# A decoder step on one core: heads of the expert programs, the first token table and the sampled tile's routing are reordered

## The chip, the cores and the metric

The kernel runs on one core of a Trainium2 chip. The metric is the device time of one execution in microseconds (us); the time before is the median of three runs. The trace is of one further execution, taken by the hardware profiler. TensorE's clock has two levels, 1.2 and 2.4 GHz; the profile gives the granted clock of a stretch as a share of the upper one (0.50 and 1.00).

## The reference, cut to what matters

One layer of a hybrid decoder is computed for a prompt of 1024 tokens and a sampled group of 64 tokens (8 sequences of 8). After the mixers, the part around the change is:

```python
x   = x + gate1 * (mixed @ w_out)
h2  = rms_norm(x, norm2_g) * (1.0 + scale2) + shift2
pg  = softmax(h2 @ rg_w + rg_b)                   # 4 groups, the best one is taken
pe  = softmax(el of that group)                   # 4 experts in it, the best two are taken
hid = silu(h2 @ wg[e]) * (h2 @ wu[e])             # 16 experts, 1024 -> 256
moe = sum over the two experts of gate * (hid @ wd[e])
y   = rms_norm(x + gate2 * moe, final_g)
```

All data are 32-bit floats. The outputs also hold keys, values and states, which the change does not touch.

## The kernel before

The work runs as a row of phases: front projections, gated MLP, attention, sampled attention, RWKV, then `project_and_experts` (the phase of the change), then `combine`. Each phase gives each engine a program of its own, with waits on semaphores between them. The order of each program is written out by hand.

**Out projection and routing.** The tokens are nine tiles: 0 to 7 of the prompt (128 rows), and the sampled tile, number `NT` = 8 (64 rows). For each, PE multiplies the mixed rows by `w_out` (`product`, L2533, and for tile 8 `product_sampled`, L2546). VectorE (DVE) applies gate and residual (`add_product`, L2865 to L2870), then, with ScalarE's sum of squares and root (`stats`, L2750 and L2753), the norm (`scale`, L2876 to L2882, and `offset`, L2889), which gives h2. A DMA stores h2 to memory (`h2_rows`; tile 6 by SP at L2356, tiles 7 and 8 by ScalarE's `store_h2`, L2769). PE transposes h2 (`turn_h2`, L2556), ScalarE copies the transposed tile to `ht` (`evacuate`, L2758), PE multiplies by the router's weights in four column groups (`route`, L2567), ScalarE copies (`keep_groups`, L2764), PE adds the groups (`add`, L2576), and DVE adds the bias (`keep_logits`, L2894) and picks group and experts in 18 small steps (`pick`, L2900 to L2914).

**Two sets of units.** The chosen (token, expert) pairs are packed into units of 64 rows, each with one expert. Eight first units come from tiles 0 to 5 alone: their counts (L2604), a chain of small DVE steps (L2946 to L2988) and a table product of 48 small matmul records (`table_early`, L2612) give the token numbers of each unit, which DVE copies to `token_a` (L2997). The late units come from all nine tiles, after tile 8 is picked.

**Experts.** A round is two units. GpSimd gathers 128 rows of h2 (L2483), PE transposes them (`turn`, L2635), DVE copies the result (`keep_x`, L3016). For each unit PE computes gate and up (`gate_up`, L2647), ScalarE applies silu (`front`, L2794), DVE copies the other half (`up`, L3021), PE transposes both (`turn_hidden`, L2657), DVE multiplies (`keep_hidden`, L3026 and L3028), PE computes the down product (`down`, L2666), and ScalarE copies it and issues its store (`back`, L2799 and L2802). SP loads the weights ahead into two buffers: 2 MB of gate and up weights for a unit in four DMAs (`load_w1`, L2380) and 1 MB of down weights (`load_wd`, L2398), each when the buffer's last user is done; it leaves a load out where a unit has the same expert as the one before it.

**What sets the order around the change.** The buffers' semaphores count from a first increment that stands for "free at the start". PE gives those of `turned`, `gu_half`, `gu_done` and `down_done` (L2625 to L2628) after `add(NT - 2)`, and DVE gives those of `x_kept`, `upped`, `hid_kept` and `hid_turned` after `offset(NT)`. GpSimd waits for `turned` before the first gather, and SP waits for `gu_half` before the first weights. PE's program waits for the eight table inputs (`early_hot`) before it begins the sampled tile's product, and goes on with the product in two parts, with the transposes of tile 6 between. After that PE does `turn(0)`, `route(NT - 1)`, `turn_h2(NT)`, `gate_up(0)`, `add(NT - 1)`, `route(NT)`, `gate_up(1)`, `add(NT)`, and then waits for `logits_kept` of tile 8 (`NT + 2`) before `turn_hidden(0)`, as both use one bank of PSUM. ScalarE does `evacuate(NT - 2)` ahead of `stats(NT - 1)`. DVE does `scale(NT)` and `offset(NT)`, then `keep_x(0)`, two picks, `up(0)`, `up(1)` and `keep_logits(NT)`.

The expert weights go into the buffer `mT`, which the products no longer read once GpSimd has copied tile 8 from it (`staged`); the down weights lie where `w_out` lay, and SP waits for the sampled tile's product (`product_done`) before it loads them.

Of the kernel before, what the change touches and what calls it, by code (L numbers as in the profile page):

```python
# [16 lines left out]
ALU = mybir.AluOpType  # L17
# [3 lines left out]
P = 128  # L21
D = 1024
KT = D // P
# [3 lines left out]
NT = SEQ // P  # L27
# [12 lines left out]
UNIT = 64  # L40
# [89 lines left out]
def bc(ap, axis, n):  # L130

    return ap.unsqueeze(axis).to_broadcast([*ap.shape[:axis], n, *ap.shape[axis:]])
# [2099 lines left out]
def project_and_experts(nc, T, keep, mod_rows, h2_rows, slot_rows):  # L2232
# [31 lines left out]
    with Phase(nc, "oe") as ph:  # L2264
# [72 lines left out]
        with ph.block() as block:  # L2337
# [182 lines left out]

            @block.tensor
            def _(pe):

                def product(n, u, half, ks=range(KT), in_place=False):
                    lo = half * 512
# [82 lines left out]
                def table_early():  # L2608
# [4 lines left out]
                                                    start=(at == 0), stop=(at == JA - 1), skip_group_check=True)  # L2613
                    last.then_inc(s["early_tabled"], 1)

                table_early()
                product_sampled(NT, 0, range(0, 4))
                turn_h2(NT - 2, 0)
                product_sampled(NT, 0, range(4, KT))
                pe.wait_ge(s["early_tokens"], 1)  # L2620
                route(NT - 2)
                turn_h2(NT - 1, 1)
                add(NT - 2)

                last = None  # L2625
                pe.sem_inc(s["turned"], 1)
                pe.sem_inc(s["gu_half"], 2)
                pe.sem_inc(s["gu_done"], 2)  # L2628
                pe.sem_inc(s["down_done"], 2)

                def turn(r):
                    pe.wait_ge(s["gathered"], r * 16 + 16)
# [34 lines left out]
                                                    start=(k == 0), stop=(k == FK - 1))  # L2667
                    final.then_inc(s["down_done"], 1)

                pe.wait_ge(s["ht_kept"], NT + 1)  # L2670
                turn(0)
                route(NT - 1)
                pe.wait_ge(s["x_kept"], 2)
                turn_h2(NT, 0)
                pe.wait_ge(s["gated_done"], NT + 2)
                gate_up(0, 0, 0)
                add(NT - 1)
                route(NT)
                gate_up(1, 1, 0)
                add(NT)  # L2680
                pe.wait_ge(s["logits_kept"], NT + 2)
                turn_hidden(0, 0)
# [56 lines left out]
            @block.scalar  # L2739
            def _(act):  # L2740
                act.dma_start(g[:, :], T["norm2_g"].to_broadcast([P, D])).then_inc(s["r_loaded"], 16)
                act.dma_start(br[:, 0:NGR], T["router_g_b"].to_broadcast([P, NGR])).then_inc(s["mod_loaded"], 16)
                act.dma_start(br[:, NGR:], T["router_e_b"].to_broadcast([P, NE])).then_inc(s["mod_loaded"], 16)
                act.sem_inc(s["ht_kept"], 1)
                act.sem_inc(s["groups_kept"], 1)

                def stats(n):
                    m, u = rows_of(n), n % 2
                    act.wait_ge(s["x1_done"], n + 1)
                    nc.scalar.activation(gated[0:m, u, :], x1[0:m, n, :], ACT.Square,  # L2750
                                         accum_out=ss[0:m, u:u + 1]).then_inc(s["sq_done"], 1)
                    act.wait_ge(s["ms_done"], n + 1)
                    nc.scalar.activation(rt[0:m, u:u + 1], ms[0:m, u:u + 1], ACT.Sqrt).then_inc(s["rt_done"], 1)  # L2753

                def evacuate(n):
                    m = rows_of(n)
                    act.wait_ge(s["h2_turned"], n + 1)
                    nc.scalar.activation(ht[:, :, 0:m], ps_x[:, :, 0:m], ACT.Copy).then_inc(s["ht_kept"], 1)  # L2758

                def keep_groups(n):  # L2760
                    m = rows_of(n)
                    act.wait_ge(s["in_groups"], n + 1)
                    act.wait_ge(s["routed"], n + 1)
                    nc.scalar.activation(by_group[:, 0:m], ps_r[:, 0:m], ACT.Copy).then_inc(s["groups_kept"], 1)  # L2764

                def store_h2(n):
                    m = rows_of(n)
                    act.wait_ge(s["h2_done"], n + 1)
                    act.dma_start(h2_rows[n * P:n * P + m, :], h2[0:m, n % 2, :]).then_inc(h2_stored[n % 2], 16)  # L2769

                stats(0)
                for n in range(FIRST_TILES):
                    evacuate(n)
                    keep_groups(n)
                    stats(n + 1)
                evacuate(NT - 2)
                stats(NT - 1)
                keep_groups(NT - 2)
                evacuate(NT - 1)
                store_h2(NT - 1)  # L2780
                stats(NT)
                keep_groups(NT - 1)
                evacuate(NT)

                last = None
                act.sem_inc(s["y_kept"], 2)
                act.sem_inc(s["gated"], 2)
                for u in range(2):
                    act.sem_inc(stored[u], 32)

                def front(i, u, r):
                    act.wait_ge(s["gu_done"], i + 3)
                    act.wait_ge(s["hid_turned"], i + 1)
                    nc.scalar.activation(hid[0:UNIT, u, :], ps_g[0:UNIT, u, 0:DE], ACT.Silu).then_inc(s["gated"], 1)  # L2794

                def back(i, u, r):
                    act.wait_ge(s["down_done"], i + 3)
                    act.wait_ge(stored[u], r * 32 + 32)
                    nc.scalar.activation(y[:, u, :], ps_y[:, u, :], ACT.Copy).then_inc(s["y_kept"], 1)  # L2799
                    act.wait_ge(s["y_kept"], i + 3)  # L2800
                    for x_, rows in enumerate(HALVES):
                        act.dma_start(slot_rows[bass.ds(unit_of(u, r, last) * UNIT, UNIT), x_ * (D // 2):(x_ + 1) * (D // 2)],  # L2802
                                      y[rows, u, :]).then_inc(stored[u], 16)

                def both(r):
                    for u in range(2):
                        back(r * 2 + u, u, r)
                        front(r * 2 + u + 2, u, r + 1)

                front(0, 0, 0)  # L2810
                keep_groups(NT)
                store_h2(NT)
                front(1, 1, 0)
                for r in range(ER - 1):
                    both(r)
                last = last_round(act)
                both(ER - 1)
                rounds(act, last, both)
                back(last * 2, 0, last)
                back(last * 2 + 1, 1, last)  # L2820
                act.wait_ge(s["exp_ready"], 2)
                nc.scalar.activation(gl[:, :, :], gl[:, :, :], ACT.Exp).then_inc(s["exped"], 1)
                nc.scalar.activation(de[:, :], de[:, :], ACT.Exp).then_inc(s["exped"], 1)
                for u in range(2):
                    wait_apart(act, stored[u], last * 32 + 64, s["all_stored"])

            @block.vector
            def _(dve):
# [5 lines left out]
                    dve.wait_ge(did, count[0])  # L2834

                dve.sem_inc(s["gated_done"], 2)
                for u in range(2):
                    dve.sem_inc(h2_stored[u], 16)
                dve.sem_inc(s["logits_kept"], 1)
# [56 lines left out]
                def pick(n):  # L2896
# [16 lines left out]
                    for c in range(2):  # L2913
                        step(V.tensor_tensor(chosen[0:m, 2 * n + c, :].rearrange("p (g e) -> p g e", e=EG), bc(pick_g[0:m, :], 2, EG),  # L2914
                                             bc(picks[0:m, c, :], 1, NGR), ALU.mult))

                add_product(0)
                scale(0)
# [83 lines left out]
                offset(NT - 1)  # L3002
                add_product(NT)
                keep_logits(NT - 2)
                scale(NT)
                offset(NT)

                dve.sem_inc(s["x_kept"], 1)
                dve.sem_inc(s["upped"], 2)
                dve.sem_inc(s["hid_kept"], 1)  # L3010
                dve.sem_inc(s["hid_turned"], 2)

                def keep_x(r):
                    dve.wait_ge(s["turned"], r + 2)
                    dve.wait_ge(s["gu_done"], r * 2 + 2)
                    nc.vector.tensor_copy(xt, ps_x[:, :, :]).then_inc(s["x_kept"], 1)  # L3016

                def up(i, u):
                    dve.wait_ge(s["gu_done"], i + 3)
                    dve.wait_ge(s["hid_turned"], i + 1)  # L3020
                    nc.vector.tensor_copy(hid[UNIT:P, u, :], ps_g[UNIT:P, u, 0:DE]).then_inc(s["upped"], 1)  # L3021

                def keep_hidden(i):
                    dve.wait_ge(s["hid_turned"], i + 3)
                    dve.wait_ge(s["down_done"], i + 2)
                    nc.vector.tensor_copy(hid_T, ps_h[:, :, 0:UNIT]).then_inc(s["half_kept"], 1)  # L3026
                    dve.wait_ge(s["half_kept"], i + 1)
                    nc.vector.tensor_tensor(hid_T, hid_T, ps_h[:, :, UNIT:P], ALU.mult).then_inc(s["hid_kept"], 1)  # L3028

                keep_x(0)  # L3030
                pick(NT - 2)
                keep_logits(NT - 1)
                pick(NT - 1)
                up(0, 0)
                up(1, 1)
                keep_logits(NT)
                keep_hidden(0)
# [309 lines left out]
```

## Time and profile before

| what | us |
|---|---|
| median of three runs (lowest, highest) | 1394.44 (1389.33, 1401.13) |
| the profiled execution, its own time | 1400.14 |
| its span, first to last instruction | 1398.5 |
| from the span's start to the end of tile 7's product | 1004.0 |
| from there to the first `turn_hidden` | 43.4 |
| from there to the end of the expert rounds | 292.6 |
| `combine` | 58.5 |

Starts are in us from the span's start. PE is TensorE's matmuls, PEld its weight loads, DVE VectorE, ACT ScalarE, POOL GpSimd, SP SyncE; a q behind an engine (SPq) is its instruction queue, where DMAs are issued. A matmul of 32-bit floats appears as more than one record, so counts are of records. L numbers are lines of the kernel before. PEclk is the granted clock of TensorE.

### The profile page before, as it was taken

To read this page: it belongs to the slowest core of one execution; us is meant where nothing else is said; L and a number is where in the kernel's file an instruction comes from. 1 tells how busy PE (TensorE), PEld (TensorE's weight loads), DVE (VectorE), ACT (ScalarE), POOL (GpSimd) and SP (SyncE) were. 2 spreads that over 40 slices of the span, in tenths; PEclk is the share of its full clock that TensorE was granted. 3 is DMA by queue.
4 is the path that set the end of the run, shared out by engine and by line. 5 is a ranking of instruction groups with operands and counts; after the bars stand their busy time and mean duration, and the time that the engine had idled before them with its cause. 6 is when DMAs were issued, how large, how long until landed. Compare 5 with 4: busy or idle time off the path is not lost. (4 is left out here: it accounts for less than half of the span.)

```text
span 1398.5 us, 28899 instructions
## 1 busy us (share of the span) xinstructions
PE 1239.4 (89%) x10977; PEld 763.0 (55%) x10977; DVE 627.0 (45%) x1178; ACT 415.1 (30%) x855; POOL 173.8 (12%) x376
## 2 busy tenths in 40 slices
PE   5899999999999788899879997899969889999964
PEld 2554466565666565455568897344444445555421
DVE  4300615464554545465645655255756222222237
ACT  3200216565566465341213232011021111111123
POOL 0100102112121332200000000400000101011040
PEclk9899999999999999899989999899979999999987
DMA  9300304101100597465310000800069999877685
GB/s 359 131 0 0 116 16 136 47 1 47 32 16 17 191 404 281 130 209 196 110 34 15 4 4 5 257 40 30 31 248 384 365 345 362 302 255 285 235 295 183
DMA packets 93348, 213.93 MB, mean 153 GB/s; under 512 B 19083, under 2 KB 42130, under 8 KB 87091
## 3 DMA queue, kind: packets, MB, share of 16 engines
q1 hardware_dynamic: 74484, 162.55, 32.8%
q0 software_dynamic: 11376, 37.50, 7.4%
q10 hardware_dynamic: 7376, 12.34, 2.6%
q8 instruction: 77, 1.26, 0.4%
q14 instruction: 35, 0.29, 0.1%
HBM read 185.03 MB, written 27.31 MB: 152 GB/s over the span
## 5 line engine op out<-in xcount | busy, mean ns | idle before, releaser
L2647 PE MATMUL oe_ps_o<-all_mT,all_hT 128*64 128x256 f32 x1344 | 159.8, 389 | 9.7 <-DMA all_mT<-in_exp_wu 9.4
L1739 PE MATMUL at_ps_p<-all_hT,mix_at_w 128*128 128x363 f32 (+1 forms) x384 | 128.1, 476 | 0.0
L2647 PEld LDWEIGHTS oe_ps_o<-all_mT,all_hT 128*64 128x64 f32 x1344 | 94.0, 139 | 62.1 <-DMA all_mT<-in_exp_wu 14.1
L1739 PEld LDWEIGHTS at_ps_p<-all_hT,mix_at_w 128*128 128x128 f32 x384 | 69.0, 189 | 52.6 <-issue 18.7
L1904 DVE TENSOR_TENSOR_SCAN mix_v_g<-mix_v_g 128x1024 f32<-128x1024 f32 (+3 forms) x32 | 46.9, 1485 | 102.7 <-ACT at_A L1850 75.4
L365 PE MATMUL fr_big<-all_mT,all_hT 128*128 128x256 f32 (+1 forms) x256 | 85.3, 498 | 3.0 <-DVE all_hT L418 3.0
L2666 PE MATMUL oe_ps_o<-all_hT 128*64 128x512 f32 x336 | 82.0, 609 | 4.8 <-DMA all_hT<-in_exp_wd 2.4
L2533 PE MATMUL oe_ps_o<-all_hT,oe_m_t 128*128 128x512 f32 x192 | 86.1, 598 | 0.0
L600 PE MATMUL rp_ps<-all_hT,kv_rp_w 128*128 128x384 f32 (+1 forms) x240 | 78.0, 480 | 0.8 <-PEq L1974 0.8
L365 PEld LDWEIGHTS fr_big<-all_mT,all_hT 128*128 128x128 f32 x256 | 50.4, 197 | 37.4 <-issue 33.4
L3021 DVE COPY all_hT<-oe_ps_o 64x256 f32<-64x256 f32 x42 | 17.9, 427 | 118.0 <-PE oe_ps_o L2647 117.7
L600 PEld LDWEIGHTS rp_ps<-all_hT,kv_rp_w 128*128 128x128 f32 x240 | 45.1, 193 | 37.6 <-issue 12.9
L2794 ACT ACTIVATE all_hT<-oe_ps_o 64x256 f32<-64x256 f32 x42 | 15.9, 378 | 158.6 <-PE oe_ps_o L2647 158.6
L1850 ACT ACTIVATE at_A<-at_ps_z,at_bias 128x512 f32<-128x512 f32 (+3 forms) x96 | 57.0, 593 | 0.0
L1860 ACT ACTIVATE rwkv_R<-at_ps_a 128x512 f32<-128x512 f32 (+3 forms) x96 | 42.7, 497 | 47.9 <-PE at_ps_a L1777 46.9
L2533 PEld LDWEIGHTS oe_ps_o<-all_hT,oe_m_t 128*128 128x128 f32 x192 | 35.2, 190 | 39.0 <-issue 38.8
L1904 DVE TENSOR_TENSOR_SCAN rwkv_g<-rwkv_g 128x896 f32<-128x896 f32 (+3 forms) x32 | 38.8, 1229 | 39.6 <-POOL at_A L1717 20.0
L2799 ACT ACTIVATE all_hT<-oe_ps_o 128x512 f32<-128x512 f32 x42 | 25.1, 597 | 99.1 <-PE oe_ps_o L2666 99.1
L1789 PE MATMUL at_ps_o<-rwkv_R,mix_v_sb 128*64 128x128 f32 x576 | 41.2, 280 | 8.8 <-ACT rwkv_R L1860 8.8
L989 PE MATMUL rc_bank<-rc_pw 64*64 64x64 f32 x1176 | 43.3, 220 | 5.9 <-issue 2.2
L989 PEld LDWEIGHTS rc_bank<-rc_pw 64*64 64x64 f32 x1176 | 39.0, 135 | 9.1 <-issue 5.1
L1777 PEld LDWEIGHTS at_ps_a<-all_ident,at_A 128*128 128x128 f32 x288 | 34.3, 140 | 16.3 <-issue 11.1
(510 smaller groups left out, 2148.7 us busy)
## 6 DMA issues: line engine op xcount, KB each, us to landing
all_mT<-in_exp_wg SPq DMA_DIRECT2D x48, 512.0 KB, 7.0
all_mT<-in_exp_wu SPq DMA_DIRECT2D x48, 512.0 KB, 8.5
all_hT<-in_exp_wd SPq DMA_DIRECT2D x24, 1024.0 KB, 10.0
sa_v<-in_cache_v POOLq DMA_DIRECT2D x64, 256.0 KB, 5.9
rp_w_mod<-in_w_mod SPq DMA_DIRECT2D x16, 1024.0 KB, 4.9
slot_rows<-all_hT ACTq DMA_DIRECT2D x84, 128.0 KB, 6.1
rwkv_R<-in_cache_k SPq DMA_DIRECT2D x32, 256.0 KB, 5.5
rwkv_B<-in_cache_k SPq DMA_DIRECT2D x32, 256.0 KB, 6.0
```

The lines of the kernel that those rows point to most:

```text
L365: last = nc.tensor.matmul(bank(i)[:, 0:hi - lo], hT[:, k, n * P:(n + 1) * P], wv[:, k, lo:hi], start=(k == 0), stop=(k == KT - 1))
L600: last = nc.tensor.matmul(ps[:, i % SLOTS, 0:hi - lo], w[:, n % 2, k, :], hT[:, k, lo:hi], start=(k == 0), stop=(k == KT - 1))
L989: return nc.tensor.matmul(out, lhsT, rhs, start=start, stop=stop, skip_group_check=True)
L1739: last = nc.tensor.matmul(third(j, x_, c), w[:, x_, k, :], hT[:, k, lo:hi], start=(k == 0), stop=(k == KT - 1), skip_group_check=True)
L1777: last = nc.tensor.transpose(ps[:, at:at + P], A[:, n % 2, h, s_ * P:(s_ + 1) * P], ident[:, :])
L1789: last = nc.tensor.matmul(ps_o[rows, t % GROUP * P:t % GROUP * P + P], v_sb[:, s_, col:col + HD], a_T[:, i % 2 * 2 + h, at:at + P], start= ...
L1850: nc.scalar.activation(A[:, n % 2, h, lo:hi], z, ACT.Sigmoid, bias=bias[:, head:head + 1]).then_inc(g["z_read"], 1)
L1860: nc.scalar.activation(a_T[:, i % 2 * 2 + h, 0:size], ps_a[:, item % 2, 0:size], ACT.Copy).then_inc(g["at_kept"], 1)
L1904: V.tensor_tensor_scan(f[:, ::-1], f[:, ::-1], f[:, ::-1], 1.0, ALU.mult, ALU.min).then_inc(g["scanned"], 1)
L2533: last = nc.tensor.matmul(ps_o[:, u, lo:lo + 512], rows, w[:, k, lo:lo + 512], start=(k == 0), stop=(k == KT - 1))
L2647: final = nc.tensor.matmul(ps_g[rows, u, 0:DE], xt[:, k, HALVES[u]], w1[:, u, x_, k, :], start=(k == 0), stop=(k == KT - 1))
L2666: final = nc.tensor.matmul(ps_y[rows, u, :], hid_T[:, k, :], wd[:, u, k, x_ * (D // 2):(x_ + 1) * (D // 2)], start=(k == 0), stop=(k == FK ...
```

## The change

PE's and DVE's first increments move to the heads of their programs. The sampled tile's product begins ahead of the table: three of its eight steps, the table, two steps, the transposes of tile 6, three steps. Tile 7 is routed ahead of `turn(0)`; the sampled tile is turned behind `gate_up(0)` and routed behind `gate_up(1)`. ScalarE takes `stats(NT - 1)` ahead of `evacuate(NT - 2)`, and `evacuate(NT)` behind the first `front`. DVE copies the first gathered rows (`keep_x(0)`) ahead of the sampled tile's norm, and `up(0)` stands between the two picks. No computation is added or left out.

```diff
             def _(pe):
+                pe.sem_inc(s["turned"], 1)
+                pe.sem_inc(s["gu_half"], 2)
+                pe.sem_inc(s["gu_done"], 2)
+                pe.sem_inc(s["down_done"], 2)
...
+                product_sampled(NT, 0, range(0, 3))
                 table_early()
-                product_sampled(NT, 0, range(0, 4))
+                product_sampled(NT, 0, range(3, 5))
                 turn_h2(NT - 2, 0)
-                product_sampled(NT, 0, range(4, KT))
+                product_sampled(NT, 0, range(5, KT))
                 pe.wait_ge(s["early_tokens"], 1)
                 route(NT - 2)
                 turn_h2(NT - 1, 1)
                 add(NT - 2)
 
                 last = None
-                pe.sem_inc(s["turned"], 1)
-                pe.sem_inc(s["gu_half"], 2)
-                pe.sem_inc(s["gu_done"], 2)
-                pe.sem_inc(s["down_done"], 2)
...
-                pe.wait_ge(s["ht_kept"], NT + 1)
+                route(NT - 1)
                 turn(0)
-                route(NT - 1)
-                pe.wait_ge(s["x_kept"], 2)
-                turn_h2(NT, 0)
                 pe.wait_ge(s["gated_done"], NT + 2)
                 gate_up(0, 0, 0)
+                turn_h2(NT, 0)
                 add(NT - 1)
+                gate_up(1, 1, 0)
                 route(NT)
-                gate_up(1, 1, 0)
                 add(NT)
...
+                stats(NT - 1)
                 evacuate(NT - 2)
-                stats(NT - 1)
                 keep_groups(NT - 2)
                 evacuate(NT - 1)
                 store_h2(NT - 1)
                 stats(NT)
                 keep_groups(NT - 1)
-                evacuate(NT)
...
                 front(0, 0, 0)
+                evacuate(NT)
+                front(1, 1, 0)
                 keep_groups(NT)
                 store_h2(NT)
-                front(1, 1, 0)
...
                 dve.sem_inc(s["gated_done"], 2)
+                dve.sem_inc(s["x_kept"], 1)
+                dve.sem_inc(s["upped"], 2)
+                dve.sem_inc(s["hid_kept"], 1)
+                dve.sem_inc(s["hid_turned"], 2)
...
                 keep_logits(NT - 2)
+                keep_x(0)
                 scale(NT)
                 offset(NT)
-
-                dve.sem_inc(s["x_kept"], 1)
-                dve.sem_inc(s["upped"], 2)
-                dve.sem_inc(s["hid_kept"], 1)
-                dve.sem_inc(s["hid_turned"], 2)
...
-                keep_x(0)
                 pick(NT - 2)
+                up(0, 0)
                 keep_logits(NT - 1)
                 pick(NT - 1)
-                up(0, 0)
                 up(1, 1)
                 keep_logits(NT)
```

The definitions of `keep_x`, `up` and `keep_hidden` only move up in DVE's program.

## Rows read from the trace of the kernel before

**Rows 1.** Stretches: length, busy PE, PEld, DVE, ACT, POOL, granted clock, DMA, GB/s.
```profile
1022.90:1031.60 8.70, 0.01 (x1) 0.04 (x1) 4.19 (x6) 2.23 (x4) 1.97 (x2) 0.52 0.90 300
1031.60:1047.40 15.80, 14.05 (x116) 9.53 (x116) 8.59 (x39) 3.14 (x6) 0.98 (x1) 0.72 0.93 345
1047.40:1340.00 292.60, 270.46 (x1936) 145.88 (x1936) 82.70 (x197) 41.69 (x85) 24.54 (x53) 0.99 0.86 316
```

**Rows 2.** The chain that ended last, between the projection and the first rounds.
```profile
1022.87 8.63 DMA oe_g<-h_rows,oe_token_a
...
1036.35 5.63 PE oe_ps_o L2647 x32
...
1047.20 0.18 DVE all_logits L2894
...
1047.42 0.51 PE oe_ps L2657 x2
...
1341.79 5.29 DMA all_mT<-slot_rows,all_slots
```

**Rows 3.** DMAs in order of time: SP's queue, then GpSimd's first gather.
```profile
1011.66 0.32 SPq L2356 DMA_DIRECT2D h_rows<-oe_h  x1
1023.38 0.34 SPq L2380 DMA_DIRECT2D all_mT<-in_exp_wg  x1
...
1022.87 1.03 POOL L2483 DMA_INDIRECT oe_g<-h_rows,oe_token_a  x1 [33.40 <-issue]
```

**Rows 4.** VectorE in order of time, from the first table to the last pick.
```profile
1010.26 0.16 DVE L2997 CAST oe_token_a<-oe_ps 128x4 uint32<-128x4 f32 x1 [0.83 <-PE oe_ps L2612]
1012.73 1.23 DVE L2870 TENSOR_TENSOR all_x<-all_x,oe_gated 128x1024 f32<-128x1024 f32 x1
1018.40 0.15 DVE L2876 TENSOR_SCALAR oe_ms<-oe_ss 128x1 f32<-128x1 f32 x1 [4.35 <-ACT oe_gated L2750]
1021.48 1.38 DVE L2865 TENSOR_TENSOR oe_gated<-oe_ps_o,oe_gate_s 64x512 f32<-64x512 f32 x2
1025.33 0.14 DVE L2876 TENSOR_SCALAR oe_ms<-oe_ss 64x1 f32<-64x1 f32 x1 [1.01 <-ACT oe_gated L2750]
1027.25 1.22 DVE L2889 TENSOR_TENSOR oe_h<-oe_h,oe_shift_s 64x1024 f32<-64x1024 f32 x1
1033.57 1.23 DVE L3016 COPY all_hT<-oe_ps_x 128x1024 f32<-128x1024 f32 x1 [5.11 <-PE oe_ps_x L2635]
1042.42 0.18 DVE L2894 TENSOR_TENSOR all_logits<-oe_ps,oe_br 128x20 f32<-128x20 f32 x1 [3.99 <-PE oe_ps L2576]
1046.40 0.77 DVE L3021 COPY all_hT<-oe_ps_o 64x256 f32<-64x256 f32 x2
```

**Rows 5.** TensorE in order of time, same stretch and the first full-clock gate_up.
```profile
1007.49 2.73 PE L2612 MATMUL oe_ps<-oe_unit_token,oe_row_hot 128*64 128x4 f32 x48 [3.45 <-DVEq L2994]
1016.13 3.65 PE L2546 MATMUL oe_ps_o<-all_hT,oe_m_t 128*64 128x512 f32 x16
1019.71 0.64 PE L2567 MATMUL oe_ps<-oe_ht,oe_wr 128*32 128x128 f32 x16
1021.62 1.09 PE L2556 MATMUL oe_ps_x<-all_ident,oe_h 128*128 128x128 f32 x8 [1.27 <-DVE oe_h L2889]
1031.59 1.94 PE L2635 MATMUL oe_ps_x<-all_ident,oe_g 128*128 128x128 f32 x8 [8.74 <-DMA oe_g<-h_rows,oe_token_a]
1051.06 3.67 PE L2647 MATMUL oe_ps_o<-all_mT,all_hT 128*64 128x256 f32 x32
```

**Rows 6.** ScalarE in order of time: tile 6's copy and tile 7's squares.
```profile
1016.23 1.03 ACT L2758 ACTIVATE oe_ht<-oe_ps_x 128x1024 f32<-128x1024 f32 x1 [8.31 <-PE oe_ps_x L2556]
1017.15 1.05 ACT L2750 ACTIVATE oe_gated<-all_x 128x1024 f32<-128x1024 f32 x1
```

**Rows 7.** Two stretches between changes of the granted clock, columns as in rows 1.
```profile
1006.30:1013.00 6.70, 5.51 (x56) 3.56 (x58) 5.28 (x11) 0.20 (x1) 0.00 (x0) 0.50 0.08 34
1023.40:1040.30 16.90, 8.02 (x52) 5.60 (x54) 7.99 (x24) 3.88 (x7) 2.45 (x3) 0.50 0.99 370
```

More of the change, by code:

```diff
@@ L2915, in pick, with keep_x, up, keep_hidden @@
                                              bc(picks[0:m, c, :], 1, NGR), ALU.mult))
+                def keep_x(r):
+                    dve.wait_ge(s["turned"], r + 2)
+                    dve.wait_ge(s["gu_done"], r * 2 + 2)
+                    nc.vector.tensor_copy(xt, ps_x[:, :, :]).then_inc(s["x_kept"], 1)
+                def up(i, u):
+                    dve.wait_ge(s["gu_done"], i + 3)
+                    dve.wait_ge(s["hid_turned"], i + 1)
+                    nc.vector.tensor_copy(hid[UNIT:P, u, :], ps_g[UNIT:P, u, 0:DE]).then_inc(s["upped"], 1)
+                def keep_hidden(i):
+                    dve.wait_ge(s["hid_turned"], i + 3)
+                    dve.wait_ge(s["down_done"], i + 2)
+                    nc.vector.tensor_copy(hid_T, ps_h[:, :, 0:UNIT]).then_inc(s["half_kept"], 1)
+                    dve.wait_ge(s["half_kept"], i + 1)
+                    nc.vector.tensor_tensor(hid_T, hid_T, ps_h[:, :, UNIT:P], ALU.mult).then_inc(s["hid_kept"], 1)
                 add_product(0)
@@ L3004, in _ @@
                 keep_logits(NT - 2)
+                keep_x(0)
                 scale(NT)
                 offset(NT)
-                dve.sem_inc(s["x_kept"], 1)
-                dve.sem_inc(s["upped"], 2)
-                dve.sem_inc(s["hid_kept"], 1)
-                dve.sem_inc(s["hid_turned"], 2)
[L3013 to L3028, printed above, removed]
-                keep_x(0)
                 pick(NT - 2)
+                up(0, 0)
                 keep_logits(NT - 1)
                 pick(NT - 1)
-                up(0, 0)
                 up(1, 1)
```

## The prediction

> **What bounds the kernel now.** I read the page's chain first, to find where waits that are not plain matmul work stand, then the stretches of the phase that the diff touches, and then each engine in order of time from 1004 to 1062 us. In the long expert stretch PE is busy for 270.46 of 292.60 us at clock 0.99 while the DMAs carry 316 GB/s [rows 1]: matmuls and weight loads nearly balance there, and the diff alters nothing in those rounds. Ahead of them stands a hole. From 1022.90 to 1031.60 PE does nothing (0.01 us), and the DMAs are 0.90 busy [rows 1]. The chain says why: the first gather takes 8.63 us, and it was issued at 1022.87 [rows 2, 3], although the token numbers that it needs were written at 1010.26 [rows 4]. GpSimd waited for the first increment of `turned`, which PE's program gives after `add(6)`. SP waited in the same way: tile 6's store goes out at 1011.66 and the first weights only at 1023.38 [rows 3]. After the hole the first `turn_hidden` starts at 1047.42, straight after DVE's last `keep_logits` at 1047.20 [rows 2]. So three things set this stretch: when the gather starts, when DVE gets the gathered rows, and DVE's row of picks behind that.
>
> **Part 1, the table inside the product.** PE is idle for 3.45 us before the table, and the table waits for DVE [rows 5]. Three of the eight steps now fill this gap. The second half of the product (four steps, 16 records) took 3.65 us at full clock [rows 5], so three steps cost 3.65 x 3/4 = 2.7 us: 1004.0 to 1006.7. The table still starts at 1007.49 and ends at 1010.2, so the token numbers stay at 1010.26. Five steps are left behind it, at most 5 x 0.91 x 2 = 9.1 us at half clock, and with tile 6's transposes (1.09, or twice that) they end between 1015.9 and 1021.5. Gain of this part by itself: nothing on DVE's path, since DVE reaches the sampled tile's product no earlier than 1018.3 (below); in the slow case it loses 3 us.
>
> **Part 2, ScalarE's order.** Tile 7's residual sum ends at 1012.73 + 1.23 = 1013.96, but its norm begins at 1018.40, after a wait of 4.35 us for ScalarE [rows 4], which copied tile 6 first, from 1016.23 [rows 6]. Squares start to norm took 1018.40 - 1017.15 = 1.25 us [rows 4, 6]. In the new order the norm begins at 1013.96 + 1.25 = 1015.2, 3.2 us earlier. Norm to end of offset is 1028.47 - 1025.33 = 3.14 us on tile 8, its end being 1027.25 + 1.22 [rows 4], so tile 7's h2 is ready at about 1018.3 instead of 1021.5. The price: tile 6's copy moves to 1015.7, and its routing to 1016.7, which nobody needs before tile 7's.
>
> **Part 3, the increments at the heads.** Eight increments at the heads run while both engines still wait for this phase's inputs; I cost them at nothing. The first gather moves from 1022.87 to 1010.45, by 12.4 us. It is queued on GpSimd before the fill of zeros and blocks nothing that is due. The first weights move from 1023.38 to just behind tile 6's store, 1012.3: 11 us. The gather's own time: 8.63 us beside weights that began 0.5 us after it [rows 2, 3]; two later gathers with no weights took 5.29 [rows 2]. I take the larger, as weights follow by 2 us here too: rows in place at 1019.2, between 1016 and 1021. The first two units' weights are 4 MB, with the gather and one store 5 MB; at the stretches' 300 to 345 GB/s [rows 1] they take 15 to 17 us, until 1027 to 1029. `gate_up(1)` needs the last quarter at about 1030. This is hidden with 1 to 3 us to spare.
>
> **Part 4, the sampled tile routed between units.** PE turns tile 7 from 1018.3 (1.09), ScalarE copies it (1.03), PE routes it (0.64), and `turn(0)` starts at 1021.2: later than the gather's end. It costs 1.0 us at full clock, 1.94 at half [rows 5]. DVE has meanwhile added tile 8, 1018.3 to 1021.0 (2.64, from 1021.48 to the end at 1024.12), and copies the gathered rows (1.23): 1023.5 at full clock. Then come tile 8's norm and offset, 3.14, to 1026.7. From there the order is pick, `up`, `keep_logits`, pick, `up`, `keep_logits`. A `keep_logits` with its pick is 1046.40 - 1042.42 = 3.98 us, of which 0.18 the first; an `up` is 0.77 / 2 = 0.39, with its gap 0.43 [rows 4]. Sum: 3.8 + 0.43 + 3.98 + 0.43 + 0.2 = 8.8 us, and `turn_hidden(0)` starts at 1035.5 instead of 1047.42: **11.9 us earlier**. PE's work lies beside this: `gate_up(0)` 1023.6 to 1027.3 at 3.67 [rows 5], tile 8's transposes and `add(7)` to 1028.6, `gate_up(1)` to 1032.3, `route(8)` and `add(8)` to 1033.3, all before DVE needs them. ScalarE's silu and copies fall into its idle time. If all of that ran at half clock, the units would take 7.3 each, the second would end at 1041, and the start would be near 1041.5: 6 us gained instead of 11.9. That is the end on that side.
>
> **Part 5, the clock.** The granted clock is 0.50 in 1006.30 to 1013.00, after the idle gap, and again in 1023.40 to 1040.30, with PE busy for 8.02 of 16.90 us [rows 7]; it did not come back during the broken work after 1031.6 but during the unbroken `gate_up(0)`. The new order has two thin spots: the short pieces from 1016 to 1023, and 1032.3 to 1035.5, where PE waits for DVE. A fall in the first is mostly covered by DVE's picks. A fall in the second meets rounds that fill PE: the first `gate_up`, caught by it in part, took 5.63 [rows 2] against 3.67 [rows 5], 2.0 us lost; the same again with even chances is 1 us.
> The Trainium skill ("TensorE: Matmul & The Clock Gate", "What's actually happening") puts it so: the slow clock is the default, and "activity releases the throttle". Taken strictly this speaks against the change, since it thins PE's work twice; the sum would be 10 instead of 11. The rows agree that idle gaps come before both slow stretches.
>
> **The sum.** 11.9 - 1.0 = 10.9 us from the start of the rounds. Everything after that is released by PE's own progress (buffers, gathers, late table), so it moves with it. Against the profiled execution: 1400.14 - 10.9 = 1389.2. This execution lies 5.7 us above the median of the runs, 1394.44; on the median's scale the forecast is **1383.5 us**, 0.8% less.
>
> **The rivals.**
> *The gather is late.* SP's weights now run ahead of the need for them, and if the gather's rows are served behind all 5 MB, it ends at 1028 instead of 1019. `turn(0)` then starts 7 us later, and 4 us are left: 1390.5. For it: DMAs 0.90 busy while the first gather ran [rows 1]. Against: it took 8.63 us there although all these weights were issued while it ran, and it now starts first.
> The Trainium skill ("DMA: Bandwidth & Descriptors", "Issuing engines are not separate DMA queues") is the rule for this case: DMAs of GpSimd and SP share the same engines and interleave, so a queue of its own does not shield the gather. The row of 8.63 us has that sharing in it.
>
> *The lead is given back.* If the DMAs alone bound the rounds, with a fixed end of their own, the earlier start would be lost in later waits: 1394. For it: 316 GB/s over the whole stretch [rows 1]. Against: each load is itself released by a unit's `gate_up` or `down` on PE, so the weights start as much earlier as the units.
>
> *More than the forecast.* `gate_up(0)` runs at full clock now, and its successors' weights lead the rounds by 3 us more than before. If the first rounds wait for weights, those 3 us count as well: 1380.
>
> *Slower.* The clock falls in the thin spot at 1033 and stays at half through the first rounds, as it stayed down for 16.90 us before [rows 7]. A unit's `gate_up` alone then costs 3.67 more, its down product about 1.9 more: 5.6 a unit. From the third unit on this eats the whole gain; five units would cost 28: 1394.44 - 11.9 + 28 = 1410. Against: rounds are unbroken work, and 1047.40 to 1340.00 ran at 0.99.
>
> **How the numbers follow.** Forecast 0.68, late gather 0.13, given back 0.07, more 0.09, slower 0.03. The runs before spread over 12 us, so medians of a few runs leave some 4 us on either side; a measurement tells about 1%, 14 us, from no change. The forecast passes 14 us in about one of five, the "more" case in half: 0.68 x 0.2 + 0.09 x 0.5 = 0.18, and a little for a larger gain in the same direction: 0.22. Slower by over 1% is 0.03, the rest 0.75. The range reaches to the late gather above and beyond "more" below: 1375 to 1391.5.
>
> **What would show it.** In the changed profile: the first gather at about 1010.5 and the first weights at 1012; no PE gap near 8 us; tile 7's norm near 1015.2; `turn(0)` near 1021 with no wait for the gather; `turn_hidden(0)` near 1035.5 behind `keep_logits(8)`; the expert stretch still 292 us long. A gather that ends past 1022, a `gate_up(1)` that waits for weights or ends past 1035, or a longer expert stretch makes the forecast wrong.

## The result and the profile after

The changed kernel takes 1388.48 us in the median of 20 runs, the kernel before 1397.44 in 20 runs; the ratio is 0.9929, with a 95% interval of 0.9910 to 0.9948. Taken of before's median, that is 9.9 us less (7.3 to 12.6); the two medians themselves lie 9.0 apart. 10.9 had been forecast. More runs moved the median of before from 1394.44 to 1397.44, so the forecast of 1383.5, which stood on the lower one, lies 5 us under the measured time.

The profiled execution has a span of 1390.6 us, 7.9 less than before. Its parts don't all go the same way. The product of tile 7 ends 6.4 us later than before, at 1010.42 instead of 1004.04, after phases that the diff does not touch. From there on I count from this end. The first `turn_hidden` comes 30.6 us behind it, where it took 43.4. From that `turn_hidden` to the end of the last `down` it is 287.6 us, where it was 289.1 (the 292.6 us of the table ahead run on to 1340.0, past the last store). These two are called the stretch and the rounds below.

The stretch and the rounds of the changed kernel, as busy time by engine (columns as in [rows 1]):

```profile
1010.40:1041.00 30.60, 22.56 (x231) 13.21 (x230) 25.25 (x70) 8.14 (x16) 3.03 (x3) 1.00 0.75 284
1041.00:1329.00 288.00, 269.22 (x1936) 145.61 (x1936) 82.75 (x197) 39.90 (x82) 24.51 (x53) 0.99 0.86 319
```

DVE is busy for 25.25 of the 30.60 us and PE for 22.56. The empty 8.70 us of [rows 1] are gone, and the granted clock is 1.00 from end to end. The rounds have the PE time and the DMA rate that they had.

The chain that ended last, in the same stretch (start, length, what):

```profile
1022.73 1.24 DVE oe_h L2892
1024.01 1.11 PE oe_ps_x L2560 x8
1025.14 1.03 ACT oe_ht L2757
1026.22 0.64 PE oe_ps L2571 x16
1026.86 1.10 PE oe_ps_x L2636 x8
1027.99 1.23 DVE all_hT L2923
...
1031.04 1.22 DVE oe_h L2892
...
1035.92 0.43 DVE all_hT L2928
...
1040.82 0.18 DVE all_logits L2897
1041.04 0.50 PE oe_ps L2658 x2
```

No DMA stands in it, where the gather's 8.63 us stood [rows 2]. It runs as part 4 said: tile 7's h2, its transposes, ScalarE's copy, its routing, `turn(0)` (L2636), DVE's copy, the sampled tile's norm, a pick, `up`, a pick, `up`, `keep_logits`, `turn_hidden`.

The DMAs in order of time, SP's queue and then GpSimd's first gather, as in [rows 3]:

```profile
1017.21 0.32 SPq L2356 DMA_DIRECT2D h_rows<-oe_h  x1
1019.15 0.34 SPq L2380 DMA_DIRECT2D all_mT<-in_exp_wg  x1
...
1016.90 1.11 POOL L2483 DMA_INDIRECT oe_g<-h_rows,oe_token_a  x1 [21.05 <-issue]
```

Behind the product's end the gather starts at 6.5 instead of 18.8 us and the weights at 8.7 instead of 19.3: 12.3 and 10.6 earlier, where 12.4 and 11 were forecast. The weights come 1.9 us behind the store, not 0.6. The 12.3 is two misses that cancel: the token numbers stand 5.3 us behind the product instead of 6.2, but the gather goes out 1.0 us after they are written and not at once.

How long this gather took from issue to landing (the last number, us):

```profile
oe_g<-h_rows,oe_token_a POOLq DMA_INDIRECT x1, 6.0
```

The forecast had put 8.63 for it. So the rows are in place at 12.5 us behind the product, 3.9 before `turn(0)` starts.

DVE's norm of tile 7, and PE's table and first two `gate_up`, in order of time:

```profile
1020.79 0.15 DVE L2879 TENSOR_SCALAR oe_ms<-oe_ss 128x1 f32<-128x1 f32 x1 [1.20 <-ACT oe_gated L2749]
```

```profile
1013.90 1.57 PE L2616 MATMUL oe_ps<-oe_unit_token,oe_row_hot 128*64 128x4 f32 x48 [0.75 <-DVEq L3014]
...
1029.72 3.67 PE L2648 MATMUL oe_ps_o<-all_mT,all_hT 128*64 128x256 f32 x32 [1.77 <-ACTq L2785]
...
1037.35 1.95 PE L2648 MATMUL oe_ps_o<-all_mT,all_hT 128*64 128x256 f32 x16 [1.11 <-DMA all_mT<-in_exp_wu]
```

The norm stands 10.4 us behind the product, 14.4 before [rows 4], and DVE's wait for ScalarE fell from 4.35 to 1.20. The table took 1.57 instead of 2.73 us [rows 5]. Two small waits stand here that the forecast had not counted. `gate_up(0)` waits for ScalarE's own first increments, which the diff left behind `keep_groups(7)`, 0.5 us after the rows are copied. The second half of `gate_up(1)` waits 1.11 us for its weights, which the forecast had hidden; the prediction had named such a wait as a sign against itself.

### The profile page after: what moved, and what is told of

Its sections match the earlier page's. It is cut to its first block and busy times, and to the rows that moved or that the text cites. A ratio compares the mean times of both kernels' runs of the same rounds, so it can differ in the third digit from the quotient of the medians.

```text
span 1390.6 us, 28897 instructions
## 1 busy us (share of the span) xinstructions
PE 1236.7 (89%) x10977; PEld 763.3 (55%) x10977; DVE 627.2 (45%) x1178; ACT 414.4 (30%) x855; POOL 173.4 (12%) x376
## 5 line engine op out<-in xcount | busy, mean ns | idle before, releaser
L2648 PE MATMUL oe_ps_o<-all_mT,all_hT 128*64 128x256 f32 x1344 | 156.4, 383 | 11.6 <-DMA all_mT<-in_exp_wu 9.8
```

The costliest lines, as they stand in the source:

```text
L2648: final = nc.tensor.matmul(ps_g[rows, u, 0:DE], xt[:, k, HALVES[u]], w1[:, u, x_, k, :], start=(k == 0), stop=(k == KT - 1))
```

## The experiments

Stretch and rounds are read from PE's instructions in order of time, one profile for each number; the ratio is to runs of the kernel before taken beside it, all from the timed runs.

| kernel | stretch, us | rounds, us | ratio (95%) |
|---|---|---|---|
| before, three profiles | 43.4, 40.2, 42.3 | 289.1, 288.0, 287.1 | 1 |
| changed, three profiles | 30.6, 32.2, 30.6 | 287.6, 288.3, 286.1 | 0.9929 (0.9910 to 0.9948) |
| heads only | 37.5 | 288.8 | 0.9971 (0.9949 to 0.9994) |
| order only | 39.2 | 285.5 | 0.9990 (0.9968 to 1.0012) |
| copy first | 33.5 | 284.7 | 0.9946 (0.9922 to 0.9970) |
| table first | 32.3 | 287.5 | 0.9964 (0.9940 to 0.9988) |
| weights early | 30.6 | 286.0 | 0.9934 (0.9907 to 0.9962) |
| picks late | 28.5 | 287.7 | 0.9933 (0.9907 to 0.9960) |
| weights after gather | 35.3 | 284.9 | 0.9955 (0.9923 to 0.9986) |

**Heads only.** Is it the increments or the order? PE's and DVE's first increments go to the heads, and nothing else moves (cut; the comments name the lines that move along):

```diff
             def _(pe):
+                pe.sem_inc(s["turned"], 1)      # and gu_half, gu_done, down_done
...
                 dve.sem_inc(s["gated_done"], 2)
+                dve.sem_inc(s["x_kept"], 1)     # and upped, hid_kept, hid_turned
```

> Before, with PE's four and DVE's four first increments at the heads and nothing else moved. Stretch meant below: from the end of tile 7's product to the first turn_hidden, 43.4 us before and 30.6 after. My theory (gather, its copy and the picks set the stretch, each in part): first gather and weights start some 11 to 12 us earlier, but turn(0) now stands behind tile 7's h2 and copy, and DVE's copy of the rows behind tile 8's norm: stretch about 35.8, 7.6 us gained, ratio to before about 0.9945. Rival, the increments are the whole change: stretch 30.6 and ratio 0.991 to 0.995 as the full change. Rival, the lead is given back in the rounds: stretch short, rounds longer than 291 us by as much, ratio 1.00.

PE in order of time, from `turn(0)` on:

```profile
1021.63 1.95 PE L2635 MATMUL oe_ps_x<-all_ident,oe_g 128*128 128x128 f32 x8 [1.07 <-ACT oe_ht L2758]
1023.51 1.08 PE L2571 MATMUL oe_ps<-oe_ht,oe_wr 128*32 128x128 f32 x16
1027.37 0.71 PE L2560 MATMUL oe_ps_x<-all_ident,oe_h 64*128 64x64 f32 x8 [2.78 <-DVE all_hT L3016]
1028.63 5.00 PE L2647 MATMUL oe_ps_o<-all_mT,all_hT 128*64 128x256 f32 x32 [0.55 <-ACTq L2787]
```

`turn(0)` waits for ScalarE's copy and no longer for the gather, and then PE waits 2.78 us for DVE's copy of the rows, which stands behind the sampled tile's norm. The stretch is 37.5, near the 35.8 that were expected, and the ratio lies between none and the whole gain. The increments alone are not the change. `turn(0)` and `gate_up(0)` at 1.95 and 5.00 us ran at half clock, in whole or in part, which the expectation had not counted.

**Order only.** The changed kernel with one piece undone: PE's increments stand behind `add(6)` again, DVE's stay at the head (cut as above):

```diff
                 add(NT - 2)
 
                 last = None
+                pe.sem_inc(s["turned"], 1)      # and gu_half, gu_done, down_done, not at the head
```

> The changed kernel with PE's four first increments back behind add(6); DVE's stay at the head, since DVE's new order needs them there. My theory: add(6) comes about 3 us earlier than before, so gather and weights start 3 to 4 us earlier, and turn(0) waits for the gather: stretch about 39.5, 3.9 us gained, ratio to before about 0.997. Rival, order is worth nothing without the increments: 43.4, ratio 1.00. Rival, the order alone does it: 30.6.

PE in order of time, `turn(0)`:

```profile
1028.31 1.95 PE L2636 MATMUL oe_ps_x<-all_ident,oe_g 128*128 128x128 f32 x8 [7.06 <-DMA oe_g<-h_rows,oe_token_a]
```

PE stands for 7.06 us before the gather's rows, as before. The stretch is 39.2, as expected (39.5), and the time is not to be told from before's. The two halves need each other: 42.0 (mean of before) - 37.5 = 4.5 us for the increments, 2.8 for the order, 10.8 for both. The first two rest on one profile each, and before's own three lie 3.2 us apart, so only the direction is shown: each half leaves PE waiting where the other half would have helped (2.78 us for DVE's copy, 7.06 for the gather).

**Copy first.** ScalarE's old order in the changed kernel:

```diff
-                stats(NT - 1)
                 evacuate(NT - 2)
+                stats(NT - 1)
```

> The changed kernel with ScalarE's evacuate(6) again ahead of stats(7). My theory: tile 7's norm comes 3.2 us later and all of DVE's chain behind it: stretch 33.9 instead of 30.6, ratio to before 2.3 tenths of a per cent above the full change. Rival, weights or gather set the stretch: 30.6, no change.

DVE's norm of tile 7, then PE's two steps behind the table, `turn(0)` and `gate_up(0)`, in order of time:

```profile
1012.36 0.15 DVE L2879 TENSOR_SCALAR oe_ms<-oe_ss 128x1 f32<-128x1 f32 x1 [2.51 <-ACT oe_gated L2749]
```

```profile
1005.58 3.27 PE L2550 MATMUL oe_ps_o<-all_hT,oe_m_t 128*64 128x512 f32 x8
...
1019.09 1.97 PE L2636 MATMUL oe_ps_x<-all_ident,oe_g 128*128 128x128 f32 x8
1022.83 5.45 PE L2648 MATMUL oe_ps_o<-all_mT,all_hT 128*64 128x256 f32 x32 [1.77 <-ACTq L2785]
```

The stretch, 33.5, is the expected one, but not for the expected reason. The norm stands 11.7 us behind the product, 1.3 later than in the changed kernel and not 3.2. Tile 6 is transposed earlier now that three steps of the product run ahead of the table, and this takes most of its copy out of the way even in the old order. The 1.3 hangs on the clock too: it fell behind the table here, the two steps took 3.27 us instead of 1.92, and tile 6's transposes start 8.1 us behind the product instead of 6.7. At the changed kernel's times the copy would end at 8.9 us (transposes until 7.8, then 1.03), before tile 7's sum is there at 9.1; by this estimate ScalarE's order is worth nothing while the clock holds. The other 1.6 us are the half clock in `turn(0)` and the pieces beside it: the second profile of the changed kernel, whose clock fell in the same pieces, has 32.2, and 33.5 is 1.3 above it. Over time the two kernels can't be told apart (0.9946 against 0.9929, the intervals overlap).

**Table first.** The product again whole behind the table:

```diff
-                product_sampled(NT, 0, range(0, 3))
                 table_early()
-                product_sampled(NT, 0, range(3, 5))
+                product_sampled(NT, 0, range(0, 5))
```

> The changed kernel with the table again ahead of the whole sampled product. As forecast (part 1 worth nothing): stretch 30.6 to 31. By what the changed profile shows (table 1.57 us at full clock, 2.73 at half): PE idles 3.4 us, the clock falls, the table ends 1.2 us later and DVE's chain behind it about 0.9 later: stretch 31.5; and the granted clock reads 0.50 over the table. Over time 0.9 us can't be told.

PE in order of time, the table, the five steps behind it and the first `turn_hidden`:

```profile
1002.06 1.57 PE L2616 MATMUL oe_ps<-oe_unit_token,oe_row_hot 128*64 128x4 f32 x48 [3.46 <-DVEq L3013]
1003.48 6.19 PE L2550 MATMUL oe_ps_o<-all_hT,oe_m_t 128*64 128x512 f32 x20
...
1030.94 0.70 PE L2657 MATMUL oe_ps<-all_ident,all_hT 128*128 128x128 f32 x2 [2.07 <-DVE all_logits L2896]
```

Here the table ran at full clock although PE had idled for 3.46 us, so the expected lateness of the table was not seen. The clock fell behind it: five steps took 6.19 us, against 4.6 at the rate of [rows 5]. Then PE, not DVE, was the late one: `turn(0)` starts 18.1 us behind the product instead of 16.4, and the stretch is 1.7 longer. So the split is worth up to 1.7 us, in executions where the clock falls behind the gap. The time is 5.0 us under before (1.7 to 8.4), that of the full change 9.9 (7.3 to 12.6); the intervals overlap, and a part of this size can't be told over time.

**Weights early.** SP loads the first two units' weights ahead of tile 6's store, and ScalarE's first increments go to its head:

```diff
                 sp.wait_ge(s["early_known"], 1)
                 sp.wait_ge(s["staged"], N)
+                load_w1(0, 0)
+                load_w1(1, 0)
+                store_tile(NT - 2)
...
                 act.sem_inc(s["groups_kept"], 1)
+                act.sem_inc(s["y_kept"], 2)
+                act.sem_inc(s["gated"], 2)
```

> The changed kernel with two more moves: SP loads the first two units' weights ahead of tile 6's store (they wait for early_known and staged only, about 3.4 us after the end of tile 7's product, instead of 8.7), and ScalarE's first increments of gated and y_kept go to its head. Rival 'more than the forecast' (a lead of the weights counts in the rounds): the 5 us of lead show as shorter rounds, 2 to 5 us, ratio to before 0.990. My theory: the wait of 1.1 us for gate_up(1)'s weights and 0.4 of the wait ahead of gate_up(0) go, but DVE's picks still end at the same time, so the stretch stays at 30.6 and the rounds, whose loads are released by PE, at 285 to 289: no difference to the changed kernel, 0.993. If the gather suffers from weights that start before it: turn(0) later than 16.4 us after the product, stretch longer by that.

PE in order of time, both `gate_up`, the first `turn_hidden` and the first `down`:

```profile
1019.17 3.67 PE L2651 MATMUL oe_ps_o<-all_mT,all_hT 128*64 128x256 f32 x32 [1.47 <-issue]
...
1023.75 3.67 PE L2651 MATMUL oe_ps_o<-all_mT,all_hT 128*64 128x256 f32 x32
...
1030.79 0.51 PE L2661 MATMUL oe_ps<-all_ident,all_hT 128*128 128x128 f32 x2 [2.37 <-DVE all_logits L2900]
...
1032.15 3.56 PE L2670 MATMUL oe_ps_o<-all_hT 128*64 128x512 f32 x8
```

The weights start 10.2 us earlier (1.4 us ahead of the product's end, where I had expected 3.4 behind it), PE waits for no weights, and the stretch is 30.6 as it was: PE now waits 2.37 us for DVE instead. Behind that wait the first `down` (L2670) takes 3.56 us, at half clock in part, where the changed kernel's took 1.94. The rounds, 286.0, are inside the spread of the others. A lead of the weights by itself is worth nothing here. The gather from issue to landing:

```profile
oe_g<-h_rows,oe_token_a POOLq DMA_INDIRECT x1, 8.3
```

So weights that start ahead of the gather cost it 2.3 us against the 6.0 of the changed kernel. It still lands 1.6 us before `turn(0)`, which stands 16.4 us behind the product as before, and so the cost does not show in the stretch.

**Picks late.** On top of that, `pick(7)` and `pick(8)` go behind `keep_x(1)`, and the count of all tiles behind the second unit:

```diff
                 keep_logits(NT - 1)
-                pick(NT - 1)
                 up(1, 1)
                 keep_logits(NT)
                 keep_hidden(0)
                 keep_x(1)
+                pick(NT - 1)
+                keep_hidden(1)
+                up(2, 0)
                 pick(NT)
                 dve.sem_inc(s["chosen_all"], 1)
-                keep_hidden(1)
-                up(2, 0)
...
                 slot(0, 0)
-                count_all()
                 slot(0, 1)
+                count_all()
-                rank_all()
                 turn(2)
+                rank_all()
```

> The same as weights_early, and DVE's pick(7) and pick(8) behind keep_x(1), with the count of all tiles one unit later. My theory (DVE's picks are the last wait of the stretch): up(1) and keep_logits(8) follow gate_up(1) directly, about 28 us after the product, and turn_hidden(0) comes at 29 instead of 30.6; 1.5 us gained if the later count costs nothing in the rounds. Rival (PE's two gate_ups and the weights set it): 30.3 or more. Over time 1.5 us can't be told for sure.

PE in order of time, the first `turn_hidden` and a later `gate_up`:

```profile
1034.29 0.50 PE L2661 MATMUL oe_ps<-all_ident,all_hT 128*128 128x128 f32 x2 [0.26 <-DVE all_logits L2900]
...
1056.23 3.67 PE L2651 MATMUL oe_ps_o<-all_mT,all_hT 128*64 128x256 f32 x32 [1.98 <-issue]
```

The stretch is 28.5: DVE's picks were its last wait. But PE waits 1.98 us ahead of the fifth unit's `gate_up` instead, and over time there is no difference to the changed kernel. No version here beats it.

**Weights after gather.** What does the early start of the weights cost the gather?

```diff
+                sp.wait_ge(s["gathered"], 16)
                 load_w1(0, 0)
                 load_w1(1, 0)
```

> The changed kernel, but SP waits for the first gather to land before the first weights. It measures what the weights cost the gather: if the engines are shared evenly, the gather alone lands in about 5.3 us instead of its time beside weights (under 9.9, as turn(0) did not wait). My theory: the gather is not late in the changed kernel, so turn(0) does not move (16.4 after the product); the weights start some 3 us later and PE waits for gate_up(1)'s: up(1) ends about 2 to 3 us after DVE's pick, stretch 32.5 to 33.5. Rival, the gather is late in the changed kernel: turn(0) comes earlier here.

SP's queue, the gather from issue to landing, and PE in order of time:

```profile
1018.11 0.35 SPq L2380 DMA_DIRECT2D all_mT<-in_exp_wg  x1
```

```profile
oe_g<-h_rows,oe_token_a POOLq DMA_INDIRECT x1, 5.3
```

```profile
1021.33 1.16 PE L2637 MATMUL oe_ps_x<-all_ident,oe_g 128*128 128x128 f32 x8
1026.95 3.33 PE L2649 MATMUL oe_ps_o<-all_mT,all_hT 128*64 128x256 f32 x16 [4.45 <-DMA all_mT<-in_exp_wu]
1032.09 1.95 PE L2649 MATMUL oe_ps_o<-all_mT,all_hT 128*64 128x256 f32 x16 [1.81 <-DMA all_mT<-in_exp_wu]
...
1034.94 4.04 PE L2649 MATMUL oe_ps_o<-all_mT,all_hT 128*64 128x256 f32 x32
```

With only a store beside it the gather landed in 5.3 us, as expected; in the changed kernel, where the weights follow 2.2 us behind it, in 6.0. `turn(0)` still starts 16.4 us behind the product: in the changed kernel the gather is not late. Beside weights that began 0.5 us behind it, it took 8.63 [rows 2], and 7.2 and 8.2 in the other two profiles of before. The Trainium skill ("DMA: Bandwidth & Descriptors", "Issuing engines are not separate DMA queues") says that such transfers interleave on the same engines; these numbers agree with it. The weights' lead counts only up to the point where it covers the stretch: 4.4 us later than in the changed kernel, it makes the stretch 35.3, more than the 33.5 expected. The wait was expected at the second unit, but it is the first `gate_up` that waits, 4.45 and 1.81 us ahead of its two halves, and the second (1034.94) does not. The first half also ran at half clock in part, 3.33 us instead of 1.95.

**Before and changed again**, for the spread of the stages; no edit.

> The kernel before, profiled once more, for the spread of its stages from one execution to the next. In the first profile: stretch 43.4, rounds 289.1, product's end at 1004.0. If the granted clock falls at other places the stretch may be 1 to 3 us shorter; if so, the 12.8 us between the two profiles overstate the change, which the runs put at 9.9 (7.3 to 12.6).

> The kernel before, a third profile. If the stretch of before moves with where the granted clock falls (43.4 with the table at half clock, 40.2 with it at full), this one lies between 39 and 45, and the two terms go together: a table of 2.73 us with 43 or more, one of 1.57 with about 40.

> The changed kernel, a second profile: stretch 30.6 where the clock holds over the short pieces, up to 32.5 where it falls there as in table_first. A mean near 31 against 41 to 42 of before gives about 10.5 us, inside the interval of the runs; 30.6 against 43.4 each time would leave some 3 us of the stretch's gain lost elsewhere.

> The changed kernel, a third profile, as the second: stretch between 30.6 and 32.5, rounds between 284 and 290 us.

PE in order of time, in the second and the third profile of before (table, in the second also the product behind it, `turn(0)`, `gate_up(0)`):

```profile
1007.67 1.57 PE L2612 MATMUL oe_ps<-oe_unit_token,oe_row_hot 128*64 128x4 f32 x48 [3.48 <-DVEq L2994]
1009.09 5.33 PE L2546 MATMUL oe_ps_o<-all_hT,oe_m_t 128*64 128x512 f32 x16
...
1029.32 1.95 PE L2635 MATMUL oe_ps_x<-all_ident,oe_g 128*128 128x128 f32 x8 [7.23 <-DMA oe_g<-h_rows,oe_token_a]
...
1034.09 4.90 PE L2647 MATMUL oe_ps_o<-all_mT,all_hT 128*64 128x256 f32 x32 [0.39 <-ACTq L2787]
```

```profile
1009.28 1.61 PE L2612 MATMUL oe_ps<-oe_unit_token,oe_row_hot 128*64 128x4 f32 x48 [3.46 <-DVEq L2994]
...
1031.97 1.94 PE L2635 MATMUL oe_ps_x<-all_ident,oe_g 128*128 128x128 f32 x8 [8.27 <-DMA oe_g<-h_rows,oe_token_a]
...
1036.73 5.96 PE L2647 MATMUL oe_ps_o<-all_mT,all_hT 128*64 128x256 f32 x32 [0.39 <-ACTq L2787]
```

And in the second profile of the changed kernel, the stretch where its clock fell, then `turn(0)` and `gate_up(0)`:

```profile
1018.40:1028.00 9.60, 6.97 (x47) 5.08 (x46) 6.29 (x11) 3.82 (x6) 0.97 (x1) 0.51 1.02 401
```

```profile
1021.52 1.97 PE L2636 MATMUL oe_ps_x<-all_ident,oe_g 128*128 128x128 f32 x8
...
1025.26 5.41 PE L2648 MATMUL oe_ps_o<-all_mT,all_hT 128*64 128x256 f32 x32 [1.77 <-ACTq L2785]
```

Before's stretch is 40.2 to 43.4 with the same code; the rule that a table at full clock goes with about 40 fell with the third profile (1.61 and 42.3), where the gather's wait and `gate_up(0)` were both about 1 us longer. The changed kernel has 30.6 where the clock holds and 32.2 where it falls over the short pieces. The means, 42.0 and 31.2, differ by 10.8 us, inside the 7.3 to 12.6 of the runs.

## Why the prediction came out as it did

- **What bounds the stretch.** Shown: the hole went with the increments (heads only against order only, 1.07 us of wait for ScalarE against 7.06 for the gather), and the chain after is the one of part 4.
- **Part 1** is a step that missed. It was costed at nothing on DVE's path. The token numbers came 5.3 us behind the product instead of 6.2, as the clock held and the table took 1.57 us, and DVE's chain came 0.9 earlier with them. The split can't claim all of that: without it the table took 1.57 to 1.61 us in three of five profiles. What it does is to fill the gap. Without the split the clock fell at the table or right behind it in all five profiles: the 16 records behind the table took 5.10 to 5.33 us in before's three and in heads only, against 3.65 at full clock [rows 5], and the 20 of table first took 6.19. With the split the eight records behind the table took 1.92 us in six profiles and longer in two (3.56 in order only, 3.27 in copy first). In table first the fall cost 1.7 us on PE's path.
- **Part 2** had the right sum for a wrong share. The norm came 4.0 us earlier, 3.2 forecast: 0.8 from the earlier tokens, and DVE's wait for ScalarE fell by 3.2 (4.35 to 1.20). Of this, 1.8 came with the old order too (2.51 in copy first), through the earlier transposes of tile 6, which the prediction had not counted. ScalarE's order makes the last 1.3, in an execution whose clock fell.
- **Part 3** held in its mechanism: 12.3 and 10.6 us against 12.4 and 11, the first partly by luck (tokens 0.9 us earlier, issue 1.0 us later). The gather's own time was mis-sized, 6.0 us instead of 8.63, without effect, since `turn(0)` stands behind tile 7. The margin of the weights did not hold: the second unit's were 1.11 us late, not 1 to 3 early, and only DVE's picks hid that (weights early: no gain without the wait).
- **Part 4** held in order and size: 11.9 forecast from the first profile, 12.8 in the changed kernel's first, of which part 1 explains 0.9.
- **Part 5** mis-sized a term. I charged the clock to the changed kernel alone and took before's execution as it stood. It was the slowest of three in this stretch (43.4, mean 42.0), so 1.4 us of the 12.8 belong to that execution and not to the change. Not all of it is the clock: against the second profile (40.2) the gather went out 0.9 us later, behind the slow table, and the gather itself took 8.6 us against 7.2. In the changed kernel the fall came in one profile of three and cost 1.6 us, 0.5 on the mean, and not at the spot behind `gate_up(1)` that I had priced but at the short pieces ahead of it, which I had called mostly covered. The priced spot showed where PE waits longer for DVE, 2.07 us in table first (`turn_hidden` 0.70 instead of 0.50) and 2.37 in weights early. These and part 1 nearly cancel: 11.9 + 0.9 - 1.4 - 0.5 is the 10.9 that was forecast as 11.9 - 1.0. That the number came out so near, 10.8 between the means and 9.9 in the runs, is in part luck.
- **The rivals.** A late gather: out, as it landed 3.9 us before `turn(0)`, and `turn(0)` did not move in weights after gather. The lead given back: out, as the rounds are 284.7 to 289.1 us in all thirteen profiles while the stretch goes from 28.5 to 43.4; their means are 288.1 before and 287.3 changed. More by the weights' lead: out, by weights early. Slower: nothing like it appeared; the rounds ran at 0.99 again.

What stays open: which share of the 9.9 us belongs to each part over time, since parts of 1 to 2 us lie within each interval, and why the product of tile 7 ends anywhere from 998.6 to 1010.4 us in thirteen profiles of nearly the same code ahead of it. That was not tried. Open too is why the clock falls at other places from one execution to the next.

## What to carry to other kernels

A semaphore's first "free at the start" increment belongs at its engine's head; one that stands late in a program holds back DMAs that have long had all they need, and the trace shows it as the time from the last thing written that the DMA needs to its issue (12.5 us at the gather here, 1.0 after the change). The label alone does not tell: GpSimd's wait reads "issue" before (33.40 us) and after (21.05), where it waits for the token numbers. Moving the increment pays in full only if the consumers of the early data are moved too: the increments gave about 4.5 us, the order 2.8, both 10.8. And a forecast that starts from one execution should first ask how far the same stretch moves between executions; here 3 us, more than a quarter of the gain.

## What was unexpected of the hardware

The same idle gap of 3.5 us ahead of the table was followed by a table at half clock in two profiles (2.73 us: before's first and heads only) and at full clock in three (1.57 to 1.61: before's second and third, table first). The full-clock tables were no escape: in those three the granted clock fell at the table's end, and the product behind it ran slow (5.33, 5.29 and 6.19 us). So the clock fell behind the gap in five profiles of five, and what differed was when; where the split fills the gap, it fell there in two of eight. In the second profile of the changed kernel the granted clock was 0.51 over 9.6 us in which PE was busy for 6.97, with no idle gap over 1.2 us ahead of it; in its first the same pieces ran at 1.00. Work in short pieces can thus run at either level, with no difference in the code. The Trainium skill ("TensorE: Matmul & The Clock Gate", "What's actually happening") has activity release the throttle; the falls behind the gap agree with it. The prediction read its first profile as if idle gaps came ahead of both slow stretches; the second began at 1023.3 us, 0.4 us into the hole of [rows 1], so at most these 0.4 us of the hole can have led to it.

The gather of 128 rows took 5.3 us beside a store, 5.8 to 6.1 with weights some 2 us behind it, 7.2 to 8.6 with weights 0.5 us behind it, and 7.9 and 8.3 with weights ahead of it. So the change also shortened the gather, by letting it start further ahead of the weights.
